# Last quad's down-projection chunks cut by output columns, a gather that reads the residual rows with a stride, and a tenth prefetched expert chunk

### What does this kernel compute?

```python
    x = x + merged @ w_out[l]
    h2 = rmsnorm(x, ffn_norm_g[l])
    x = x + hierarchical_moe(h2, w_group_router[l], w_expert_router[l], w_gate[l], w_up[l], w_down[l])
    return rmsnorm(x, final_norm_g)

    # inside hierarchical_moe, for every expert e (top-1 group, top-2 experts in it):
    #   w_gate, w_up: (32, 2048, 512), w_down: (32, 512, 2048)
    def expert_block(args):
        xblk, e = args
        return (jax.nn.silu(xblk @ w_gate[e]) * (xblk @ w_up[e])) @ w_down[e]
    # y[token] += yb * buf_w
```

### Which lines change?

The copy `h2` is dropped: the gather takes columns `c, c+16, ...` of `xr` as its weights, and the gain `gE` is multiplied in when the gathered tokens are copied out of PSUM. The sums of the experts go to a tile of their own, `acc`, in the place of `h2`; until the first addition this place holds a tenth chunk (`spare`). The gain's broadcast load of 1 MB goes, so the half chunk in `gain` is fetched first. The gathers of a step are spread between the matmuls, a keep-busy burst is cut from 16 to 8, and the last step is unrolled: its last four chunks hold 512 output columns of all four experts each, with rows of 2 KB instead of 16 KB.

```diff
+    acc = late[:, 0:SLOT].rearrange("p (m d) -> p m d", m=TB)
+    x_chunks = xr.rearrange("q m (p c) -> q m c p", c=KC)
-    h2 = late[:, 0:SLOT].rearrange("p (m c d) -> p m c d", m=TB, c=KC)
-    outS = late[:, 0:SLOT].rearrange("p (m d) -> p m d", m=TB)
+    outS = xr
+    spare = late[:, 0:SLOT]
...
+            if first:
+                load_extra(1)
             for j in range(QCH):
+                if first and j == EXTRA:
+                    continue
-                if not first or j > 2 * MRING:
+                if not first or j > 2 * MRING + 1:
                     sp.wait_ge(s_used, it * QCH + (j + 1))
-                elif j > EXTRA:
-                    sp.wait_ge(s_used, j)
+                elif j > EXTRA + 1:
+                    sp.wait_ge(s_used, j - 1)
...
+                if first and j == 7:
+                    sp.wait_ge(s_pu, G_D + 2 * PT + AHEAD)
+                    load_extra(0)
...
+                elif first and j == EXTRA + 1:
+                    sp.dma_start(spare, w[0, :, e, k0:k0 + 8, :].rearrange("p c f -> p (c f)")).then_inc(
+                        spare_landed, 16)
...
+                    slot = ring[s].rearrange("p (e c n) -> p e c n", e=QUAD, c=2)
+                    for c in range(2):
+                        src = w_down_q[bass.ds(q, 1), :, :, 2 + c, e * 512:(e + 1) * 512].rearrange(
+                            "q p e n -> p (q e) n")
+                        sp.dma_start(slot[:, :, c, :], src).then_inc(landed[s], 16)
...
-        pool.dma_start(gain[:], ffn_g[0:1, :].to_broadcast([P, D])).then_inc(s_gain, 16)
+        pool.dma_start(gE[:], ffn_g[0].rearrange("(p c) -> p c", c=KC)).then_inc(s_gain, 16)
...
-        for k in range(2):
-            pool.wait_ge(s_x2, 4 * k + 4)
-            for m in range(TB):
-                cols = slice(k * 1024, (k + 1) * 1024)
-                pool.tensor_tensor(h2[:, m, :, k * HD:(k + 1) * HD].rearrange("q c p -> q p c"),
-                                   xr[:, m, cols].rearrange("q (p c) -> q p c", c=KC),
-                                   gain[:, cols].rearrange("q (p c) -> q p c", c=KC), ALU.mult).then_inc(s_h2, 1)
...
-        keep_busy(KEEP_BUSY // 2)
-        pe.wait_ge(s_h2, 4)
+        keep_busy(KEEP_BUSY // 4)
...
-                        mm = pe.matmul(ps[:, bank, k * P:(k + 1) * P], h2[:, m, 4 * b + k, :], selG[:, m, :],
+                        mm = pe.matmul(ps[:, bank, k * P:(k + 1) * P], x_chunks[:, m, 4 * b + k, :], selG[:, m, :],
                                        start=(m == 0), stop=(m == 1), skip_group_check=True)
...
                     if i == 0 and c == 2:
                         gather(0, range(2, 4))
-                        gather(1)
+                        gather(1, range(0, 2))
                         pe.wait_ge(s_xd, 3 * it + 2)
+                    if i == 0 and c == 4:
+                        gather(1, range(2, 4))
...
-                if i == 0:
+                if i == 1:
                     gather(2)
                     gather(3)
...
-            for c in range(4):
+            for c in range(2 if final else 4):
...
+            for n in range(4):
+                mlanded(pe, it, 20 + n, more=1)
+                down(2, n)
+                down(3, n)
+                combine(2 * n)
+                combine(2 * n + 1)
...
-                dve.tensor_copy(xgT[:, c0:c1, :].rearrange("p c s -> p (c s)"),
-                                ps[:, bank, c0 % 4 * P:(c0 % 4 + c1 - c0) * P]).then_inc(s_xd, 1)
+                src = ps[:, bank, c0 % 4 * P:(c0 % 4 + c1 - c0) * P].rearrange("p (c s) -> p c s", s=P)
+                dve.tensor_tensor(xgT[:, c0:c1, :], src, gE[:, c0:c1].unsqueeze(2).to_broadcast([P, c1 - c0, P]),
+                                  ALU.mult).then_inc(s_xd, 1)
...
-                act.copy(xgT[:, 4 * b:4 * b + 4, :].rearrange("p c s -> p (c s)"),
-                         ps[:, 4 + b, :]).then_inc(s_xa, 1)
+                for k in range(4):
+                    c = 4 * b + k
+                    ins = act.activation(xgT[:, c, :], ps[:, 4 + b, k * P:(k + 1) * P], ACT.Copy,
+                                         scale=gE[:, c:c + 1])
```

More of the change, by code:

```diff
@@ L144, in build @@
     gain = sb("gain", [P, D])
+    gE = sb("gE", [P, KC])
     wr = sb("wr", [P, KC, RC])
@@ L230, in build @@
     count8 = temp(8)
-    steps_i = temp(2).bitcast(I32)
+    steps_i = temp(3).bitcast(I32)
     selE = temp(TB * P).rearrange("p (m e s) -> p m e s", m=TB, e=QUAD)
@@ L284, in build @@
     s_At, s_Bt = sem("branch_a_read"), sem("branch_b_read")
-    s_x2, s_sq2, s_h2 = sem("x2_ready"), sem("x2_squares"), sem("h2_ready")
+    s_x2, s_sq2 = sem("x2_ready"), sem("x2_squares")
     s_x2t, s_2d, s_2a = sem("x2_turned"), sem("x2T_by_dve"), sem("x2T_by_act")
@@ L301, in build @@
     s_out = [sem(f"out_half{k}_ready") for k in range(2)]
-    extra_landed = sem("extra_chunk_landed")
+    extra_landed, spare_landed = sem("extra_chunk_landed"), sem("spare_chunk_landed")
     w_in_c = w_in[0].rearrange("(c k p) n -> c p k n", c=4, p=P)
@@ L316, in mslot, with mlanded @@
     def mslot(it, j):
-        return MORDER[j if isinstance(it, int) and j < EXTRA else (j - 1) % MRING]
-    def mlanded(eng, it, j):
+        return MORDER[j if isinstance(it, int) and j < EXTRA else (j - 2) % MRING]
+    def mlanded(eng, it, j, more=0):
         first = isinstance(it, int)
@@ L324, in mlanded @@
             eng.wait_ge(extra_landed, 32)
+        elif first and j == EXTRA + 1:
+            eng.wait_ge(spare_landed, 16)
         elif first and j in LATE:
@@ L329, in mlanded, with expert_words @@
             base = 16 * (DENSE // DRING) if s < DRING else 0
-            turn = 0 if first and j < EXTRA else (j - 1) // MRING
+            turn = 0 if first and j < EXTRA else (j - 2) // MRING
             if s in [MORDER[k] for k in LATE]:
                 turn -= 1
-            eng.wait_ge(landed[s], it * (16 * QCH // MRING) + base + 16 * (turn + 1))
-    def expert_words(it, i, e, n):
+            eng.wait_ge(landed[s], it * (16 * QCH // MRING) + base + 16 * (turn + 1 + more))
+    def expert_words(it, i, e, n, final=False):
         j = 4 * i + e
@@ L342, in expert_words @@
             return extra[n // 4][:, n % 4 * 512:n % 4 * 512 + 512]
+        if isinstance(it, int) and j == EXTRA + 1:
+            return spare[:, n * 512:(n + 1) * 512]
+        if final and i == 5:
+            at_word = (e * 2 + n // 4) * 512
+            return ring[mslot(it, 20 + n % 4)][:, at_word:at_word + 512]
         return ring[mslot(it, j)][:, n * 512:(n + 1) * 512]
@@ L394, in _, with load_quad, load_extra @@
             load_dense(c, G_D + 8 * (c + 1), w_out_h[c % 2, :, :, cols], 8)
-        def load_quad(it):
+        def load_quad(it, final=False):
             q, first = it % NQ, isinstance(it, int)
+            def load_extra(k):
+                rows = slice(8 + 4 * k, 12 + 4 * k)
+                sp.dma_start(extra[k], w_gate_q[0, :, 0, rows, :].rearrange("p c f -> p (c f)")).then_inc(
+                    extra_landed, 16)
+            if first:
+                load_extra(1)
             for j in range(QCH):
-                if not first or j > 2 * MRING:
+                if first and j == EXTRA:
+                    continue
+                if not first or j > 2 * MRING + 1:
                     sp.wait_ge(s_used, it * QCH + (j + 1))
-                elif j > EXTRA:
-                    sp.wait_ge(s_used, j)
+                elif j > EXTRA + 1:
+                    sp.wait_ge(s_used, j - 1)
                 elif j < 2:
@@ L426, in load_quad @@
                                          quarters[j - LATE[0]], 16)
-                elif first and j == EXTRA:
-                    for k in range(2):
[L429 to L434, removed]
+                elif first and j == EXTRA + 1:
+                    sp.dma_start(spare, w[0, :, e, k0:k0 + 8, :].rearrange("p c f -> p (c f)")).then_inc(
+                        spare_landed, 16)
                 else:
@@ L440, in load_quad @@
                         src = w_down_q[bass.ds(q, 1), :, e, c0:c0 + 2, :].rearrange("q p c n -> p (q c n)")
-                    sp.dma_start(ring[s], src).then_inc(landed[s], 16)
+                    if not (final and i == 5):
+                        sp.dma_start(ring[s], src).then_inc(landed[s], 16)
+                        continue
+                    slot = ring[s].rearrange("p (e c n) -> p e c n", e=QUAD, c=2)
[3 more added lines that the diff above has]
+                        sp.dma_start(slot[:, :, c, :], src).then_inc(landed[s], 16)
         load_quad(0)
-        sp.wait_ge(s_steps, 2)
-        n_steps = sp.value_load(steps_i[0:1, 0:1], min_val=NQ, max_val=NQ * (T // SLOTS))
-        with sp.Fori(1, n_steps) as it:
+        sp.wait_ge(s_steps, 3)
+        last = sp.value_load(steps_i[0:1, 1:2], min_val=NQ - 1, max_val=NQ * (T // SLOTS) - 1)
+        with sp.Fori(1, last) as it:
             load_quad(it)
+        load_quad(last, final=True)
```

(109 more changed lines are left out.)

### What does the profiler show before the change?

One profiled execution on the slowest core, in us unless ns is written; L12 is line 12 of the kernel. 1 busy time (PEld: TensorE's weight loads), 2 busy tenths in 40 slices (PEclk: granted clock), 3 DMA queues, 4 the chain that ended last, 5 costly groups with the idle time before them and its releaser, 6 DMA issues.

```text
span 1644.7 us, 18378 instructions
## 1 busy us (share of the span) xinstructions
PE 1241.0 (75%) x7010; PEld 758.9 (46%) x7010; DVE 537.2 (33%) x1007; ACT 407.9 (25%) x752; POOL 47.3 (3%) x66
## 2 busy tenths in 40 slices
PE   7999999999999999984654845845845646556654
PEld 6888888877887888741221311311311311211211
DVE  4655567666667675520200200200200101001003
ACT  4544445555566554410000000000000000000001
POOL 2000001010100000200000000000000000000001
PEclk9999999999999999996787877977977977868877
DMA  9655545444444647779999999999999999999993
GB/s 327 248 193 204 203 170 190 154 154 153 153 154 183 226 161 285 268 328 427 428 428 428 428 428 428 429 428 428 428 428 428 429 428 428 429 428 429 428 428 147
DMA packets 73384, 530.11 MB, mean 322 GB/s; under 512 B 4528, under 2 KB 4720, under 8 KB 49024
## 3 DMA queue, kind: packets, MB, share of 16 engines
q1 hardware_dynamic: 72432, 524.87, 78.4%
q0 software_dynamic: 912, 4.70, 0.8%
HBM read 527.46 MB, written 2.10 MB: 322 GB/s over the span
## 4 chain that ended last, share of the span: by engine, by line
PE 55%; DMA 39%; DVE 2%; SPq 1%; issue 1%; ACT 0%; DVEq 0%; ACTq 0%; POOLq 0%
DMA late<-in_w_up 25%; DMA late<-in_w_down 14%; PE ps L539 12%; PE ps L541 12%; PE ps L540 12%; PE ps L859 9%; PE ps L886 5%; SPq L441 1%; PE ps L827 1%; PE ps L816 1%; PE ps L529 0%; DMA g<-in_mix_norm_g 0%; DVE split L944 0%; PE ps L736 0%; ACT split L1423 0%
## 5 line engine op out<-in xcount | busy, mean ns | idle before, releaser
L859 PE MATMUL ps<-arena,late 128*32 128x512 f32 x1776 | 272.2, 690 | 197.9 <-DMA late<-in_w_up 108.8
L944 DVE TENSOR_TENSOR split<-arena,split 128x512 fp32r<-128x512 f32 x448 | 307.1, 694 | 240.0 <-ACT split L1423 237.6
L539 PE MATMUL ps<-split 128*128 128x512 f32 x896 | 358.7, 400 | 4.6 <-DVE split L944 2.6
L541 PE MATMUL ps<-split 128*128 128x512 f32 x896 | 350.5, 391 | 0.0
L540 PE MATMUL ps<-split 128*128 128x512 f32 x896 | 349.9, 391 | 0.0
L1423 ACT CAST split<-arena 128x512 fp32r<-128x512 f32 x448 | 274.8, 622 | 274.7 <-PE ps L541 274.1
L886 PE MATMUL ps<-arena 128*32 128x512 f32 x896 | 147.5, 736 | 148.9 <-DMA late<-in_w_down 83.4
L859 PEld LDWEIGHTS ps<-arena,late 128*32 128x32 f32 x1776 | 71.9, 124 | 370.5 <-issue 279.0
L539 PEld LDWEIGHTS ps<-split 128*128 128x128 f32 x896 | 168.9, 188 | 39.2 <-issue 3.9
L541 PEld LDWEIGHTS ps<-split 128*128 128x128 f32 x896 | 168.7, 188 | 36.6
L540 PEld LDWEIGHTS ps<-split 128*128 128x128 f32 x896 | 169.2, 189 | 32.4
(11 more groups left out here) (252 smaller groups left out, 665.6 us busy)
## 6 DMA issues: line engine op xcount, KB each, us to landing
arena<-in_w_gate SPq DMA_DIRECT2D x63, 2048.0 KB, 19.1
arena<-in_w_down SPq DMA_DIRECT2D x56, 2048.0 KB, 20.2
arena<-in_w_up SPq DMA_DIRECT2D x46, 2048.0 KB, 18.0
arena<-in_w_in SPq DMA_DIRECT2D x39, 2048.0 KB, 7.7
late<-in_w_up SPq DMA_DIRECT2D x15, 2048.0 KB, 27.0
arena<-in_w_out SPq DMA_DIRECT2D x8, 2048.0 KB, 7.9
late<-in_w_down SPq DMA_DIRECT2D x8, 2048.0 KB, 28.3
arena<-in_w_branch_sb SPq DMA_DIRECT2D x4, 2048.0 KB, 8.4
```

Source lines behind the costliest of these rows:

```text
L539: pe.matmul(o, xH[:, kc, cols], wH[b], start=start, stop=False)
L541: mm = pe.matmul(o, xH[:, kc, cols], wL[b], start=False, stop=stop)
L859: mm = pe.matmul(ps[SLOTS * e:SLOTS * e + SLOTS, up, :], xgT[:, kc, SLOTS * e:SLOTS * e + SLOTS], expert_words(it, i, e, c), start=(kc == ...
L944: dve.tensor_tensor(wL[b], piece_of_ring(c), wH[b].bitcast(F32), ALU.subtract).then_inc(s_wl, 1)
```

### What were the times without the change?

| what | value |
|---|---|
| median of 3 runs | 1647.11 us (1647.0 to 1647.51) |
| the profiled execution: time, its span | 1646.52 us, 1644.7 us |
| bytes over the span | 530.11 MB, mean 322 GB/s |
| TensorE busy, mean granted clock | 1241.0 us (75%), 0.883 |
| chain that ended last | PE 55%, DMA 39%, DVE 2% |
| 0 to 700 us: PE busy, DMA share, GB/s | 684.52 us, 0.56, 202 |
| 640 to 660 us (chunks of `w_out` with rows of 2 and 4 KB) | DMA share 1.00, 394 GB/s |
| 960 to 1060 us: PE busy, clock, DMA share, GB/s | 58.90 us, 0.78, 1.01, 429 |
| L816, the gather's weight loads | 512, mean 198 ns |
| L859 (gate and up), idle time before | 197.9 us, most of it ended by a DMA |

### What was expected?

From about 713 us the kernel was taken as bound by weight transfers, DMA full at 428 GB/s, TensorE with slack. 4.9 (chunk) + 0.6 (burst) + 12 (end) - 1 (2 KB rows) = 16.5 us saved: 1630.6 us, range 1626.0 to 1636.0.

### Faster or slower?

Run time stayed within half a per cent, down by 0.22%.

The changed kernel took 1643.42 us (median of 10 runs, 1641.84 to 1646.07) beside 1647.53 us of the kernel before (10 runs, 1646.93 to 1648.54): the ratio is 0.9978, with a 95% interval of 0.9970 to 0.9986. So it is faster by 4.1 us, where 16.5 us were forecast. The profiled execution has a span of 1642.0 us (1644.7 before).

What follows compares the result with a forecast made beforehand.

Steps and rivals of the forecast that it cites:

- the scaling with the gain and the strided reads cost TensorE, VectorE and ScalarE slack only: Gather and its copy out of PSUM: the added work was claimed to use only idle engine time, counted at no us.
- The rival that was named for a slower end, 1656 us: Gathers: stride-64-byte weight loads take eight times 198 ns, first chunk held over 11 us, about 1656 us; slower had chance 0.03.
- every quad nearly fills TensorE: Part of the slower case: with weight loads at eight times 198 ns, TensorE has almost no slack per quad; about 1656 us.
- The start of the stream: About 704.5 to 713.8 us, DMA nearly idle: one more chunk saves 4.9 us, the halved burst 0.6 us.
- The tenth chunk: Start of the weight stream: one more 2 MB chunk fetched in the idle stretch, 2.1 MB at 428 GB/s, saves 4.9 us.
- the shorter keep-busy burst: Before the first gather: halving 16 matmuls starts it up to 1.4 us earlier, perhaps at a low clock; 0.6 us counted.
- The copy by GpSimd had long ended: Start of the stream: dropping GpSimd's copy was claimed to save nothing, as it had finished long before.
- The end: After the last weights land: 18.5 us of work shrinks to about 5.8 us plus 0.7 for waits, saving 12 us.
- behind it, where no change was forecast: After the last addition: the norm and the stores were claimed to be unchanged.
- the last 8 matmuls: After the last landing: 8 matmuls remain, claimed to take 1.7 us at the low clock, within the 5.8 us left.
- The rows of 2 KB: Last chunks, 8 MB: shorter rows may transfer slower, as the dense phase's 394 GB/s suggests, costing 1 us more.

### Why was the prediction wrong?

**The main cause of the outcome.** The change wins 19 us at the two ends of the stream of weights (7.2 and 11.8 us) and loses 15 us of them again in the middle, where strided weight loads, together with the new placement of the gathers, let the DMA engines run dry at every change of quad, that is from one group of four experts to the next. With adjacent columns in the gather, and nothing else of the change undone, the kernel took 1623.3 us, 20.1 us less than the changed kernel's 1643.4 and 24.6 less than the kernel before.

**The step that failed: "the scaling with the gain and the strided reads cost TensorE, VectorE and ScalarE slack only".** It rested on averages: TensorE 59% busy between 960 and 1060 us, and transfers full. But the ring has eight slots, and they are released in fours. When a quad ends, the four chunks issued then keep the DMA engines busy for 19.6 us (8.4 MB at 428 GB/s), and what follows them can be issued only when TensorE has combined, gathered and used the first gate chunks of the next quad. At the first change of quad this took 23.55 us from release to release before and 27.63 us in the changed kernel, with the DMA engines idle for about 2.6 us. So there they run dry from about 25 us on, an estimate (27.63 less 2.6), and the kernel before had some 1.5 us to spare at this change, its tightest, not the 40% of its time that the busy share suggests. The strided weight loads (a median of 311 instead of 192 ns) added 2.7 us to this way, TensorE's wait for ScalarE's scaled copies 1.2 us. At the other six changes 1.7 us more came from matmuls at half clock (granted 0.50) right behind this wait. The seven dips lack 20.7 us; 15.0 us are left as the loss, because outside the dips the transfers ran at 431 instead of 428 GB/s, for a reason that no run shows. The runs bear this out:

| kernel | gather's columns | placement | release to release, first change, us | the other six, us | MB from 735 to 1580 us | time, us |
|---|---|---|---|---|---|---|
| changed | strided | changed | 27.63 | 28.5 to 28.6 | 355.40 | 1643.4 |
| changed | strided | as before | 25.97 | 25.0 to 25.3 | 361.93 | 1633.4 |
| changed | adjacent | changed | 25.17 | 21.6 to 23.3 | 363.77 | 1623.3 |
| changed | adjacent | as before | 22.16 | 20.0 to 21.6 | 364.09 | 1623.1 |
| before | adjacent | as before | 23.55 | 20.0 to 21.7 | 361.84 | 1647.9 |
| before | strided | as before | 25.86 | 24.9 to 25.2 | 358.17 | 1657.0 |

No change of quad that took up to 23.6 us shows a dip; those of 24.9 to 26.0 us lose between nothing and some 2 us each, and those of 28.5 us about 3 us. So a way shorter than about 24 us brings nothing more, and what goes beyond it is paid at every change. The exact limit is open, as changes of about 25 us lost different amounts. The kernel before with nothing but the stride added went from 1647.9 to 1657.0 us: the stride added 47 us to TensorE's busy time from 735 to 1580 us, and it cost 9.1 us, as most of it was slack.

The rival that was named for a slower end, 1656 us, was this very mechanism, weight loads with a stride, but it was given eight times the 198 ns as the size that matters. Measured were 1.6 times, and they were enough to spend most of the gain, since the condition ("every quad nearly fills TensorE") was the wrong one: what has to be full is not the quad but the way between two releases.

**That strided reads would slow the transfers themselves** did not hold: in 2 us in which TensorE loaded strided weights without a pause the DMA engines moved 426 GB/s, and with every strided read left in place the old placement alone gave 10.0 us back. The Trainium skill's "SBUF — State Buffer", section "SBUF: two separate sides", says the same, that transfers and compute engines do not contend there; the trace agrees.

**The start of the stream, 5.5 us forecast, 7.2 us measured.** The tenth chunk was sized rightly (4.9 us). For the shorter keep-busy burst 0.6 us were counted, from a first gather up to 1.4 us earlier at a clock that may rise later; what is not the chunk measured 2.3 us. The first gather began at 702.05 instead of 707.88 us. Some 1.4 of these 5.8 us are the burst, as forecast: in the kernel before the selection was ready at 706.47 us, but the burst of 16 matmuls from 704.51 us held the gather until 707.88 us.

```profile
705.99 0.48 DVE L1335 TENSOR_SCALAR arena<-arena,cell 128x128 f32<-128x128 f32 x2
...
707.88 1.86 PE L816 MATMUL ps<-arena,late 128*128 128x128 f32 x8
```

The other 4.4 us were overlooked. "The copy by GpSimd had long ended" was wrong. In the kernel before it ran until 699.96 us, and two VectorE operations on 128 x 2 cells beside it took 2.29 us each; without it they took 0.16 and 0.17 us. First the kernel before, then the changed one:

```profile
692.94 7.01 POOL L502 TENSOR_TENSOR late<-arena,gain 128x1024 f32<-128x1024 f32 x3
...
695.36 2.29 DVE L1209 TENSOR_TENSOR cell<-cell 128x2 f32<-128x2 f32 x1
697.69 2.29 DVE L1210 TENSOR_SCALAR cell<-cell 128x2 f32<-128x2 f32 x1
```

```profile
694.95 0.16 DVE L1241 TENSOR_TENSOR cell<-cell 128x2 f32<-128x2 f32 x1
695.14 0.17 DVE L1242 TENSOR_SCALAR cell<-cell 128x2 f32<-128x2 f32 x1
```

The router's chain ended 4.4 us earlier for it. The first release came only 3.45 us earlier (708.80 instead of 712.25 us), since the gather and its copy took 0.7 us longer and the first matmuls behind them 3.64 us after 1.93. The granted clock was 0.50 from about 703 to 709 us in both kernels, so the earlier start fell into the slow stretch. The first matmuls, the kernel before and then the changed one:

```profile
710.26 1.93 PE L859 MATMUL ps<-arena,late 128*32 128x512 f32 x16 [0.52 <-DVE late L1342]
```

```profile
705.10 3.64 PE L877 MATMUL ps<-arena,late 128*32 128x512 f32 x16 [0.94 <-DVE late L1376]
```

In the kernel before with the stride added, which keeps GpSimd's copy, the two small operations took 2.29 us again.

**The end, 12 us forecast, 11.8 us measured.** From the last weight transfer to the end of the span it was 31.9 us and is 20.1 us. Of the 11.8 us, 11.1 lie ahead of the end of the last addition (1633.3 and 1631.3 us) and 0.7 behind it, where no change was forecast. One term was right by luck, the last 8 matmuls with 1.7 us at the low clock. The trace has two records for each of these float32 matmuls, and in the kernel before four records took about 0.85 us at the low clock, so the 16 records would have taken some 3.4 us. They ran at a granted clock of 1.00 and took 1.92 us. They start at 1625.86 us, behind the combines of the third column block.

**The rows of 2 KB, 1 us forecast, 0.9 us measured:** the last chunks passed at 409 instead of 428 GB/s. At the 394 GB/s of the dense phase, from which the 1 us was argued, 8.4 MB would have cost 1.7 us.

Summed by these measurements: 7.2 and 11.8 us won, 15.0 and 1.3 us lost, 2.7 us left between the two profiled spans. Without the loss in the middle, the 17.7 us left would have been close to the 16.5 us forecast.

### What carries over to other kernels?

Where a stream of transfers is full, measure the slack of the engine that releases its buffers between two releases, in the tightest place (here the change of quad: 1.5 us), and not by its busy share over the whole (59%). Once that slack is spent, what is added is paid again at every turn; a saving beyond it counts nothing. A short wait on this way can cost more than itself, as here 1.2 us of waiting and 1.7 us of matmuls at half clock behind it. A layout copy made once for TensorE's weights may be worth its time where those weights are loaded again in every step: here the stride alone took 9 us in the kernel before, and 10 to 20 us in the changed one.

### What did the runs show of the hardware?

- A float32 weight load of 128 x 128 with a stride of 64 bytes takes a median of 311 ns, one of adjacent words 192 ns. The Trainium skill's "Advanced Engine Details and Errata", section "SBUF Cachelines", says that accesses which each fall on another line of 16 bytes pay a penalty; the trace agrees, and puts it at 1.6 times here.
- VectorE operations of 0.16 us took 2.29 us while GpSimd worked on float32 operands of 128 x 1024, each about as long as one of GpSimd's operations (9.34 us for four). The Trainium skill's "SBUF — State Buffer", section "Who interferes with whom", describes this as a port pair that one of the two holds for a whole instruction; the trace agrees.
- In six of seven changes of quad of the changed kernel the granted clock of TensorE fell from 1.00 to 0.50 right after the engine had stood still for 1.2 us behind a strided gather. It stayed there for about 3.4 us, and four matmul records took 0.85 us instead of 0.43. After the same wait at the first change it stayed at 1.00, and so it did with adjacent columns, looked at in the third change. No run shows why.
- Outside the dips the transfers of the changed kernel ran at a mean of 431 GB/s (slices of 21 us), those of the kernel before at 428. No run here tells what makes the difference.
